# Masked key products behind the first inversion level, and another spread of the fills

**Profile.** The page is one execution under the profiler, slowest core; times in us unless marked ns, Lnnn a source line. Parts: engine busy times, 40 slices in busy tenths (PEclk is TensorE's granted clock), DMA queues, the critical chain, the costliest instruction groups (busy, mean ns, idle before and its releaser), DMA issues.

```text
span 821.8 us, 13649 instructions; the slowest of 8 cores (814.5 to 821.8 us)
## 1 busy us (share of the span) xinstructions
PE 700.0 (85%) x6062; PEld 389.5 (47%) x6062; DVE 236.8 (29%) x362; ACT 168.2 (20%) x278; POOL 47.7 (6%) x46
## 2 busy tenths in 40 slices
PE   4999999999999999899879999996666667666665
PEld 3877879555555656553238795442212222212111
DVE  3748946955413331134151242100000000000000
ACT  4474745031521111012010112200000000000000
POOL 0354322000000000000000000000000000000000
PEclk9999999999999999999999999999999999999999
DMA  8985545898698999969999999999999999999995
GB/s 260 336 250 167 191 168 203 269 326 279 192 331 290 334 341 342 344 224 327 346 345 338 334 339 343 342 323 341 345 345 338 332 343 345 344 333 337 345 347 190
DMA packets 44394, 249.97 MB, mean 304 GB/s; under 512 B 3952, under 2 KB 4080, under 8 KB 17840
## 3 DMA queue, kind: packets, MB, share of 16 engines
q1 hardware_dynamic: 43744, 246.14, 88.8%
q0 software_dynamic: 448, 2.88, 1.1%
q10 hardware_dynamic: 144, 0.08, 0.1%
HBM read 248.83 MB, written 0.26 MB: 303 GB/s over the span
## 4 chain that ended last, share of the span: by engine, by line
PE 53%; DMA 40%; DVE 4%; issue 1%; ACT 1%; SPq 0%; ACTq 0%; DVEq 0%
DMA ring<-in_panels 14%; PE st L512 11%; PE st L533 7%; PE mb L560 7%; PE st L472 6%; DMA vT<-in_panels 5%; DMA ring<-in_out_panels 4%; DMA gates<-in_panels 4%; DMA kT<-in_out_panels 4%; DMA vecs<-in_panels 4%; DMA hn<-in_panels 4%; PE st L952 4%; PE st L589 3%; PE st L591 2%; PE st L590 2%; PE st L704 2%
## 5 line engine op out<-in xcount | busy, mean ns | idle before, releaser
L533 PE MATMUL st<-ring,vecs 128*64 128x512 f32 x360 | 85.5, 600 | 30.4 <-DMA ring<-in_panels 30.0
L1728 DVE TENSOR_TENSOR chain<-st,vecs 128x256 f32<-128x256 f32 x11 | 4.7, 424 | 230.7 <-ACT vecs L1340 230.7
L512 PE MATMUL st<-ring,hn 128*64 128x512 f32 x272 | 67.6, 601 | 0.0
L533 PEld LDWEIGHTS st<-ring,vecs 128*64 128x64 f32 x360 | 24.5, 136 | 81.2 <-issue 46.6
L1030 ACT ACTIVATE by_tokens<-st,rs 128x512 f32<-128x512 f32 x23 | 15.8, 689 | 193.9 <-PE st L533 193.9
L589 PE MATMUL st<-whi,xhi 128*128 128x512 f32 x128 | 51.3, 401 | 2.4 <-DVE wlo L1394 1.8
L591 PE MATMUL st<-wlo,xhi 128*128 128x512 f32 x128 | 49.9, 390 | 0.0
L590 PE MATMUL st<-whi,xlo 128*128 128x512 f32 x128 | 49.9, 390 | 0.0
L472 PE MATMUL st<-hn,ring 128*128 128x128 f32 (+1 forms) x224 | 39.2, 336 | 11.6 <-DMA ring<-in_panels 10.1
L1069 ACT ACTIVATE whi<-ring 128x512 fp32r<-128x512 f32 x64 | 40.1, 631 | 43.1 <-PE st L591 41.0
L472 PEld LDWEIGHTS st<-hn,ring 128*128 128x128 f32 x224 | 34.2, 200 | 16.4 <-DMA ring<-in_panels 10.1
(11 more groups left out here) (354 smaller groups left out, 1004.1 us busy)
## 6 DMA issues: line engine op xcount, KB each, us to landing
ring<-in_panels SPq DMA_DIRECT2D x139, 1024.0 KB, 17.2
vecs<-in_panels SPq DMA_DIRECT2D x22, 1024.0 KB, 32.0
MTT<-in_panels SPq DMA_DIRECT2D x13, 1024.0 KB, 32.0
kT<-in_panels SPq DMA_DIRECT2D x10, 1024.0 KB, 25.1
vT<-in_panels SPq DMA_DIRECT2D x10, 1024.0 KB, 25.0
hn<-in_panels SPq DMA_DIRECT2D x10, 1024.0 KB, 34.2
ring<-in_out_panels SPq DMA_DIRECT2D x8, 1024.0 KB, 33.8
gates<-in_panels SPq DMA_DIRECT2D x6, 1024.0 KB, 33.3
```

The lines of the kernel that those rows point to most:

```text
L512: last = mm(b[q, :], tokens(k), w[n][:, k % KW * NC:(k % KW + 1) * NC], start=k == 0, stop=k == kd - 1)
L533: last = mm(b[halves[k % 2], :], tokens(k), w[:, k % KW * NC:(k % KW + 1) * NC], start=k < 2, stop=k >= kd - 2)
```

**Old kernel.**

- median of 3 runs: 823.38 us (822.47 to 851.02)
- profiled execution: 823.87 us; span of its slowest core 821.8 us
- spans of the 8 cores: 814.5 to 821.8 us
- mean granted TensorE clock: 0.991 to 0.999
- TensorE matmul busy: 700.0 us (85%)
- VectorE / ScalarE / GpSimd busy: 236.8 / 168.2 / 47.7 us
- moved by DMA: 249.97 MB, mean 304 GB/s
- waits of TensorE for panels after 385 us: 85.5 us in all

**Computes.**

```python
q, k, v, p_rwkv, gates = jnp.split(hn @ w_in[l], [...], axis=-1)
o_att = window_sink_attention(rope(rms_norm(q, ...)), rope(rms_norm(k, ...)), v, sinks) @ w_att_o[l]
o_rwkv = rwkv7_time_mix(p_rwkv, ...) @ w_rwkv_o[l]
h = h + (sig(g_att) * o_att + sig(g_rwkv) * o_rwkv) @ w_mix_out[l]
h = h + memory_cross_attention(rms_norm(h), rms_norm(mem), ...)
h = h + swiglu(rms_norm(h), w_ffn_in[l], w_ffn_out[l])

# inside rwkv7_time_mix, 16 heads of 64 features
def step(state, inp):
    r_t, w_t, k_t, v_t, a_t, b_t = inp
    sa = jnp.einsum('bhij,bhj->bhi', state, a_t)
    state = state * w_t[:, :, None, :] + sa[..., None] * b_t[:, :, None, :] + v_t[..., None] * k_t[:, :, None, :]
    y = jnp.einsum('bhij,bhj->bhi', state, r_t)
    return state, y
```

**Modification.** The four masked key products move from before rot_q to the end of level 1, in front of the own products; VectorE's masking of them moves likewise. Where they stood 7 fills are now 6 ("rot_q"), and 2 go with mak0. In the recurrence 11 fills become 16, those before yT go from 8 to 4. The wait for prep_k stands in front of its next reader too.

```diff
-FILLS = {"ma0": 2, "ma2": 4, "mak0": 4, "mak2": 3, "fb0": 3, "sc0": 4, "fk0": 3, "fv0": 4, "fv2": 4, "o": 6, "nrk": 1}
+FILLS = {"ma0": 2, "ma2": 4, "rot_q": 6, "mak0": 2, "fb0": 3, "sc0": 4, "fk0": 3, "fv0": 4, "fv2": 4, "o": 6, "nrk": 1}
 for _l in range(1, LEVELS):
     FILLS |= {f"x0_{_l}": 3, f"z0_{_l}": 2, f"z1_{_l}": 3, f"z2_{_l}": 2}
-for _c in range(NCH):
-    FILLS |= {f"w{_c}": 1, f"u{_c}": 1, (f"s{_c}" if _c < NCH - 1 else "y"): 1}
-FILLS |= {"w0": 0, "yT": 8}
+FILLS |= {"u0": 1, "s0": 1, "w1": 2, "u1": 2, "s1": 2, "w2": 1, "u2": 2, "s2": 2, "w3": 1, "u3": 1, "y": 1, "yT": 4}
...
-         + [f"mak{g}" for g in range(4)] + ["rot_q", "rot_k", "v_T"] + [f"fb{j}" for j in range(3)]
+         + ["rot_q", "rot_k", "v_T"] + [f"fb{j}" for j in range(3)]
...
     if _l == 1:
-        WORKS += ["nrb", "nrk", "bonus"]
+        WORKS += [f"mak{_g}" for _g in range(4)] + ["nrb", "nrk", "bonus"]
...
             products("ma2", A3, A4)
             products("ma3", A3, A4)
-            pe.wait_ge(s["prep_k"], 1)
-            for g in range(4):
-                products(f"mak{g}", k_til, A4)
+            fill(FILLS["rot_q"])
             pe.wait_ge(s["qk_normed"], 1)
...
+            pe.wait_ge(s["prep_k"], 1)
             for n in range(3):
                 flip("fk", k_til, n)
...
                 if l == 1:
+                    pe.wait_ge(s["prep_k"], 1)
+                    for g in range(4):
+                        products(f"mak{g}", k_til, A4)
                     own_products()
...
-            for g in range(4):
-                b = split(done(f"mak{g}")[:, :], 8)
-                v_.tensor_tensor(makT[:, 8 * g:8 * g + 8, :], b, over(up, 8), MUL).then_inc(s["mak_ready"], 1)
-                dve.wait_ge(s["mak_ready"], g + 1)
-                dve.sem_inc(work_read(f"mak{g}"), 1)
-
...
                 if l > 1:
                     continue
+                for g in range(4):
+                    b = split(done(f"mak{g}")[:, :], 8)
+                    v_.tensor_tensor(makT[:, 8 * g:8 * g + 8, :], b, over(up, 8), MUL).then_inc(s["mak_ready"], 1)
+                    dve.wait_ge(s["mak_ready"], g + 1)
+                    dve.sem_inc(work_read(f"mak{g}"), 1)
                 for n, (name, dst) in enumerate((("nrb", nrb), ("nrk", nrk))):
```

**Outcome.** The edit cost 1.8% of the run time.

| | before | changed |
|---|---|---|
| median of 6 runs | 826.96 us (822.47 to 851.02) | 840.56 us (838.35 to 871.32) |
| ratio of the runs compared | | 1.0184, 95% interval 1.0115 to 1.0253 |
| profiled execution | 823.87 us, span 821.8 us | 838.35 us, span 836.3 us |
| TensorE matmul busy, slowest core | 700.0 us | 730.6 us |

The forecast was 820.3 us, with a range of 816.0 to 824.5 us; the changed kernel is slower. Each ratio here leaves out the slowest runs of a kernel (more than 1.5% above its fastest, or with one half of the chip over 1% behind the other at a lower clock), but in all six runs of the changed kernel at least one pair of neighbouring cores had a lower granted clock.

A forecast was written before the change was run, and what follows sets the result against it. The prediction took the stream of weight panels to set the end, with TensorE's order mattering only where a full ring stops it. From 823.4 us, 6.5 us won less 3.6 given back, 2.9 net, gave 820.3 us, range 816.0 to 824.5.

The forecast's parts named there:

- the opening one: From about 387 us to the end TensorE waits for panels, DMA queues never idle, so the stream sets the end.
- A new wait of 2.7 us ahead of the rotation: Six fills end near 185.7 us, but VectorE has the normalised queries only at 188.4 us: 2.7 us idle.
- The stream stops 3.6 us longer at 250 us: Own products, which free three panel slots, come 3.6 us later, so the stream's existing stop at 250 us lengthens by that.
- The fills nearly end the stop at 350 us, 6.5 us won: Five more fills in the recurrence consume 2.5 panels earlier, nearly ending the 350 to 360 us stop: up to 6.5 us won.
- The slower way that was named: Release at 250 us costs its full 3.6 us; later recurrence brings fills too late for the 350 us stop: 827 us.
- A slack of 1.5 us before w1 goes: The 1.5 us slack before recurrence step w1 disappears, but is paid for by fills where nothing waited.
- rwkv_o starts 2 to 3 us later and mix has room for it: After the recurrence, rwkv_o starts 2 to 3 us later; the mix stage, which waits for panels, can absorb it.

The follow-up runs named there:

- second comparison: The changed kernel run again, unaltered, beside the kernel before on the second chip: 842.69 us, ratio of the runs compared 1.0011 (0.9944 to 1.0077).
- the first comparison: The original measurement of the changed kernel against the kernel before, six runs each: 840.56 against 826.96 us, ratio 1.0184.

**Why the prediction was wrong.**

The forecast was 820.3 us, 2.9 us under the kernel before: 6.5 us won by fills that use panels earlier in the recurrence, 3.6 us given back because the moved key products delay the release of three panel slots. (From 823.4 us that sum gives 820.5 us; no term stands for the other 0.2 us.) Measured was a ratio of 1.0184.

**The main cause of the measured outcome is the granted clock of TensorE, which the forecast took for constant.** In every one of the six runs at least one pair of neighbouring cores had a mean clock under 0.965. In the profiled execution cores 0 to 3 run at 0.81 for about 160 us, from 382 or 388.5 us on, and end at 833.6 to 836.3 us; cores 4 to 7 keep their clock and end at 814.0 to 824.0 us, where the kernel before had 814.5 to 821.8 us. The slowest core counts, so one pair is enough.

**The step that failed with it is the opening one, that from about 387 us on TensorE only waits for panels, so that its pace matters no more.** From 480 to 560 us it hardly waits: before the change TensorE was busy there for 77.25 of 80 us, so it had under 3 us of slack. At 0.81 it falls behind (78.56 of 80 us busy, with less done). It frees slots later, the stream is unused for 13.6 us in that part, and the stream bounds all that follows. Those 13.6 us are most of the 15 us between the two groups of cores.

The Trainium skill, in "TensorE: Matmul & The Clock Gate", Part 1 on the clock gate, tells of a peak-current limiter that takes a whole die to 13/16 of the clock once three of its cores run dense matmuls, and holds while the load lasts. By the level, 0.81, the traces agree. By the extent they don't. In the profiled run of the new fills alone, cores 0 and 1 had mean clocks of 0.956 and 0.957 and cores 2 and 3, of the same die, 0.993 and 0.998; with dense matmuls on all eight cores, 29 of 44 runs of the kernel before on two chips had no pair under 0.975; and the return came after about 160 us with TensorE as busy as before. The measurement decides here.

**Which half of the change brings the low clock was told apart on one chip; why it does was not.** Call a pair of neighbouring cores (0 and 1, 2 and 3, and so on) low when the mean clock of one of them is under 0.975. With the key products moved and the old fills, one run of ten had a low pair; with the new fills and the products at their old place, seven of ten, and the kernel before on that chip had 6 of 25. On a second chip the changed kernel had one in 7 of 10 runs and the kernel before in 9 of 19, which by itself tells nothing. Filling the new pauses behind y with matmuls did not help (8 of 10 on the first of these chips), so they are not the cause. Taken together, that chip had a low pair in 15 of 20 runs with the new fills and in 7 of 35 with the old ones. Ten more matmuls in the recurrence of the kernel before, with no panel used earlier, gave 10 of 12, against 9 of 19 beside it. That points to TensorE's busier recurrence, but not firmly. In the one such run that was profiled the clock fell 65 us ahead of the first added matmul, so these did not bring that drop, and a trial with zeros as operand met a chip that behaves in another way. What in the new fills makes the drops more frequent stays open.

**What the prediction's own sum is worth, with the clock up.** In a second comparison, 10 runs of the changed kernel had three without a low pair, at 831.4 us in the median, where the kernel before took 829.5 us: 1.9 us slower and not 2.9 us faster.

- *A new wait of 2.7 us ahead of the rotation*: right, 2.8 us on every core. Its follow-up was missed. On three of the eight cores the clock then falls to 0.50, the 1.2 GHz level. On core 1, after the pause that ends at 188.4 us, eight matmuls of the fills take 1.93 us, which take 1.06 us on core 0, where the clock stays up:

```profile
186.00:188.00 2.00, 0.00 (x0) 0.00 (x0) 1.96 (x3) 0.00 (x0) 0.00 (x0) 1.00 0.99 300
188.00:190.00 2.00, 1.58 (x5) 0.93 (x6) 0.36 (x1) 0.00 (x0) 0.00 (x0) 0.93 1.00 313
190.00:192.00 2.00, 2.00 (x11) 0.32 (x9) 1.62 (x3) 0.38 (x1) 0.00 (x0) 0.50 1.05 306
192.00:194.00 2.00, 2.00 (x10) 0.58 (x8) 1.93 (x7) 0.00 (x0) 0.00 (x0) 0.71 1.09 299
```

- *The stream stops 3.6 us longer at 250 us*: nearly right, 4.1 us longer (5.6 against 1.5 us, the mean of the cores). As the price of the moved products it was too small: they alone cost 7.3 us with the old fills. In that kernel's trace 23.7 us of the stream were unused between 200 and 390 us, 4.2 us more than in the trace of the kernel before. But that trace is of the first comparison, where that kernel ran some 7 us faster, and its full stream too: 342 GB/s on core 1 from 560 to 700 us, against 339 GB/s. Within one chip the two measures agree better: the kernel with only the products moved has some 13 us more unused than the one with only the new fills, and is 11.0 us slower (837.9 against 826.9 us).
- *The fills nearly end the stop at 350 us, 6.5 us won*: the stop at 340 to 360 us did go, from 6.9 to 0.0 us. But only 3.7 us were won with the fills alone, and in the whole change 4.0 us of it came back as a stop between 360 and 390 us. This is the term of the sum that failed. A likely reason, argued and not tested, is that more fills early means fewer behind y, and while TensorE waits there it frees no slots. The unused time of the stream from 200 to 390 us was 19.5 us before and 19.9 us after.
- *The slower way that was named, 3.6 us lost in full and the stop at 350 us not shortened, 827 us*: half of it. The loss came, and the stop did go from its place.
- *A slack of 1.5 us before w1 goes*: misread. The row is a pause in the middle of w1's products, in which TensorE waits for nothing that the profile shows, and the changed kernel has it too (1.7 us on core 1). It is no wait for another engine that a fill could cover.
- *rwkv_o starts 2 to 3 us later and mix has room for it*: it started 6.1 us later in the mean of the cores (377.5 against 371.4 us). The cores at full clock made most of this up in mix and behind it, as they ended like those of before.

**What to carry to other kernels.**

Weigh a change that keeps TensorE busier also by the clock: look at the cores' granted clocks in every run, and compare cores at full clock with each other, before any theory of waits. Before calling TensorE's pace free, look for a stretch in which it is busy nearly throughout, even if the stream is full there too. A stop of a stream behind a full ring moves with the steps that free its slots; follow these to the end of the serial part before counting the stop as won. And price a new pause of TensorE not by its length alone, as the clock may start low after it.

**What the runs showed of the hardware.**

- A drop to 0.81 belongs to a pair of neighbouring cores: in six traced runs both cores of a pair fall within about 0.3 us of each other, each counted from its own start, as near 382.5 us on cores 2 and 3 of the changed kernel, while its cores 4 to 7 stay free of it.
- In the first comparison and on two chips such a drop lasted about 160 us wherever it began: from 275, 375, 382, 388.5, 393.5, 400 and 401.5 us on. It cost the pair some 15 us of span (median 841 against 826 us for cores with and without it, changed kernel, second comparison). Every run past 855 us in these groups had a core with a mean clock under 0.94, where one drop gives about 0.96; that fits two drops or more, but none of them was traced.
- Chips differ: the same kernel before had a low pair in 6 of 25 and 9 of 19 runs on two of them, and on a third every core had a mean clock under 0.985 in all 11 runs, at almost the same median (831.4, 832.7 and 832.4 us).
- Pauses of TensorE at issue, with nothing that the profile shows to wait for, took 2.3 to 5.5 us per core between 200 and 390 us in the kernel before, 1.8 to 7.2 us in the changed one, and 0 to 1.2 us with the ten matmuls added in the recurrence. What they are was not tried.
